# Last block of a three-block network: where its state tables are made, in which order its projections run, and which GEMMs run inside its attention

**Profiler page.** One profiled execution on the slowest core, in us unless ns is written; L12 is line 12 of the kernel. 1 busy time (PEld: TensorE's weight loads), 2 busy tenths in 40 slices (PEclk: granted clock), 3 DMA queues, 4 the chain that ended last, 5 costly groups with the idle time before them and its releaser, 6 DMA issues.

```text
span 3432.7 us, 54466 instructions
## 1 busy us (share of the span) xinstructions
PE 3296.2 (96%) x21472; PEld 2975.1 (87%) x21472; DVE 1408.5 (41%) x2165; ACT 1063.2 (31%) x1487; POOL 1280.7 (37%) x589
## 2 busy tenths in 40 slices
PE   8999989999999999999989998999998878999999
PEld 8999988898999999999989887788886666678887
DVE  4121443477521223121343487522137797452212
ACT  4222333322332224222333323422233334343222
POOL 3444432122444434444432132444442650144443
PEclk9999999999999999999999999999999986899999
DMA  4333322133333323332322133333333422133333
GB/s 130 89 89 92 89 61 51 46 94 107 96 92 92 92 85 94 92 92 88 91 63 57 49 93 109 101 98 92 97 93 92 105 63 89 37 101 92 97 92 98
DMA packets 544843, 298.64 MB, mean 87 GB/s; under 512 B 23281, under 2 KB 528625, under 8 KB 544561
## 3 DMA queue, kind: packets, MB, share of 16 engines
q1 hardware_dynamic: 514128, 258.77, 26.5%
q10 hardware_dynamic: 30560, 37.72, 3.3%
HBM read 278.36 MB, written 16.91 MB: 86 GB/s over the span
## 4 chain that ended last, share of the span: by engine, by line
PE 63%; issue 25%; DVE 5%; POOL 5%; ACT 1%; ACTq 1%; POOLq 0%; DMA 0%; DVEq 0%; SPq 0%
PE pair L567 37%; PE pair L565 26%; POOL wl L467 5%; DVE tmp L1712 1%; DVE negt L1781 0%; DVE negt L1791 0%; PE aux L590 0%; DVE top L1790 0%; DVE tmp L1710 0%; DVE rstd L1348 0%; DVE tmp L1698 0%; ACTq L1238 0%; PE aux L914 0%; DVE hT L1806 0%; DVE S5P L1712 0%
## 5 line engine op out<-in xcount | busy, mean ns | idle before, releaser
L467 POOL TENSOR_TENSOR wl<-raw,wh 128x1024 fp32r<-128x1024 f32 (+4 forms) x549 | 1220.6, 2225 | 2134.8 <-ACT wh L957 2127.6
L957 ACT ACTIVATE wh<-raw 128x1024 fp32r<-128x1024 f32 (+4 forms) x549 | 527.9, 964 | 452.0 <-DMA raw<-ffn_w_down 156.6
L1335 DVE TENSOR_TENSOR tmp<-pair,rstd 128x528 f32<-128x528 f32 (+1 forms) x222 | 155.7, 702 | 819.5 <-PE pair L567 501.4
L567 PE MATMUL pair<-xh,wh 128*128 128x264 f32 x3072 | 462.2, 290 | 18.3 <-DVE xl L1344 12.3
L567 PE MATMUL pair<-xh,wl 128*128 128x264 f32 x3072 | 446.9, 285 | 0.9 <-POOL wl L467 0.9
L567 PE MATMUL pair<-xl,wh 128*128 128x264 f32 x3072 | 447.7, 285 | 0.0
L567 PEld LDWEIGHTS pair<-xh,wh 128*128 128x128 f32 x3072 | 404.5, 190 | 26.3 <-ACT wh L957 9.4
L567 PEld LDWEIGHTS pair<-xl,wh 128*128 128x128 f32 x3072 | 404.6, 189 | 0.0
L567 PEld LDWEIGHTS pair<-xh,wl 128*128 128x128 f32 x3072 | 403.1, 189 | 1.2 <-POOL wl L467 1.2
L1354 DVE SCALAR_TENSOR_TENSOR hT<-pair,hT 128x528 f32 (+3 forms) x144 | 100.9, 701 | 486.1 <-PE pair L567 273.0
L565 PE MATMUL pair<-xh,wh 128*128 128x512 f32 x1064 | 280.2, 403 | 1.2 <-DVE R L1335 1.2
(11 more groups left out here) (314 smaller groups left out, 4023.5 us busy)
## 6 DMA issues: line engine op xcount, KB each, us to landing
raw<-ffn_w_gu SPq DMA_DIRECT2D x176, 512.0 KB, 3.8
raw<-w_in SPq DMA_DIRECT2D x103, 512.0 KB, 3.9
raw<-ffn_w_down SPq DMA_DIRECT2D x64, 512.0 KB, 3.8
raw<-ffn_w_down SPq DMA_DIRECT2D x32, 384.0 KB, 3.3
raw<-w_out SPq DMA_DIRECT2D x24, 512.0 KB, 3.8
raw<-w_ffn_gate SPq DMA_DIRECT2D x22, 512.0 KB, 3.8
raw<-w_ffn_up SPq DMA_DIRECT2D x22, 512.0 KB, 3.8
gate_scratch<-gst ACTq DMA_DIRECT2D x32, 256.0 KB, 2.2
```

The lines of the kernel that those rows point to most:

```text
L467: nc.gpsimd.tensor_tensor(wl[:, k % SPL, 0:n], raw[:, k % SPL, 0:n], wh[:, k % SPL, 0:n].bitcast(F32), ALU.subtract).then_inc(S["split_don ...
L567: mm = nc.tensor.matmul(pp[:, h, 0:th], wk, x[:, kk, t0 + h * th:t0 + (h + 1) * th], start=first, stop=last)
L957: nc.scalar.activation(wh[:, k % SPL, 0:n], raw[:, k % SPL, 0:n], ACT.Copy).then_inc(S["split_hi"], 1)
L1335: v.tensor_tensor(halves(dst, th), psum_pair(0 if alone else k, th), halves(scale, th), ALU.mult).then_inc(S["evacuated"], 1)
```

**Timings so far.**

- median of three runs: 3437.07 us (3436.99 to 3441.18)
- profiled execution: 3434.71 us, span 3432.7 us, mean granted clock 0.974
- TensorE busy: 3296.2 us, 96%
- VectorE / ScalarE / GpSimd busy: 1408.5 / 1063.2 / 1280.7 us
- granted clock by fortieths of the span: 9 everywhere, but for 8 6 8 in slices 33 to 35

**Reference program.**

```python
h = _rms(x, norm1_g)                                   # x is itself the output of rms_norm(h, final_norm)
u, q, k, v, qi, ki, wi, gates = split(h @ w_in)        # 512, 512, 64, 64, 256, 64, 4, 2048 columns
y_ssm = _s5_branch(u, A_re, A_im, log_dt, B, C, D_skip, w_glu, b_glu)
q, k, ki = _rms(q), _rms(k), _rms(ki)                  # per head of 64
y_att = _dsa_branch(q, k, v, qi, ki, wi)               # index scores choose 128 keys per query
merged = sigmoid(g_ssm) * (y_ssm @ w_proj_ssm) + sigmoid(g_att) * (y_att @ w_proj_attn)
x = x + merged @ w_out
x = x + (silu(h2 @ w_ffn_gate) * (h2 @ w_ffn_up)) @ w_ffn_down        # h2 = _rms(x)
```

**Change tried.** The state tables' scalar part (`discretise`) moves from the last block's projections into the second FFN of the layer before (`s5_tables`) and its residual (`both`), where the squares of the second norm are now summed as well. Angles are kept in turns, so that a reduction is two operations instead of six. The 13 input units run in another order (`IN2`), index scores follow two by two between them, the turning of the tables uses two PSUM banks of its own (`sb`), and ScalarE takes over copies of VectorE (`responses`). Two gate units come ahead of the four parts instead of eight, eight within them as before, and the other six in attention, in slices of two and one of a unit's eight parts of depth (`PLAN2`); GLU units and output units are sliced there as well. The gates are loaded back at step 16 instead of 4. Sigmoids become tanh with the factor 0.5 taken up later. The multiplication of hT by its gain moves into attention.

```diff
-        EARLY = 8
-        SKIP_AT, GLU_AT, PROJ_AT = 9, 15, 23
+        IN2 = (10, 11, 12, 9, 8, 0, 1, 2, 3, 4, 5, 6, 7)
+        KI, VW, K2, U0, Q0 = 2, 3, 4, 5, 9
+        EARLY = 2
+        LATE = EARLY + 8
+        MORE2 = [(U_GATE2 + g, KD) for g in range(LATE, 16)] + [(U_GLU + j, 4) for j in range(4)] + [(U_PROJ2 + m, 4) for m in range(KD)]
+        GELU_AT, GLU_AT, PROJ_AT = 9, 14, 24
+        def slices2(n):
+            if n == GELU_AT + 1:
+                return 6, 3
+            if n < GLU_AT:
+                return 2, 1
+            return (2, 2) if n < GLU_AT + 4 or n >= PROJ_AT else (0, 0)
...
+        sb = [pair[i][:, 1, :] for i in range(2)]
...
             for j in range(13 + EARLY):
                 gemm(None, U_IN2 + j, KD, (xh, xl), th,
-                     sums=(x2, SEQ) if j == 0 else None)
-                if j == 0:
-                    norm_sum(x2 + KD, SEQ)
+                     sums=((x2, SEQ), (x2, SEQ, aux67, A32)) if j == 0 else None)
...
-                if 18 <= j < 21:
-                    for x in range(4):
-                        index_scores(4 * (j - 18) + x)
+                if 5 <= j < 11:
+                    index_scores(2 * (j - 5))
+                    index_scores(2 * (j - 5) + 1)
+                if j == 8:
+                    rows_of_chunk(0)
+                if j == 9:
+                    responses(0)
...
             for b in range(4):
-                gate2(EARLY + 2 * b)
                 pe.wait_ge(S["wt_copied"], b + 1)
...
                 mm.then_inc(S["x_done"], 1)
-                gate2(EARLY + 2 * b + 1)
-                pe.wait_ge(S["mk_copied"], b + 1)
+                gate2(EARLY + 2 * b)
                 pe.wait_ge(S["z_ok"], b + 1)
                 nc.tensor.matmul(bank[2], swap, z_out, start=True, stop=True).then_inc(S["zs_done"], 1)
...
+                gate2(EARLY + 2 * b + 1)
+            def more2(n, slot):
+                for k, kt, kk in PLAN2.parts[n][slot]:
+                    if k < U_GLU:
+                        xs = (xh, xl)
+                    elif k < U_PROJ2:
+                        xs = (ah, al)
+                        pe.wait_ge(S["gl_ready"], kk + 1)
+                    else:
+                        xs = (ah[:, 4:8, :], al[:, 4:8, :])
+                        pe.wait_ge(S["yo_ready"], DEPTH * 8 + kk + 1)
+                    gemm(None, k, kt, xs, th, part=(kk,))
...
             def s5_out(n):
-                if n == 4:
+                if n == GLU_AT + 2:
                     for x in range(2):
                         act.wait_ge(gate_stored[x], (DEPTH * KD + KD) * 16)
                     act.wait_ge(S["gemm_done"], U(None, U_GLU) + SPL)
                     act.dma_start(gates2, gscr[:, :, 0:SEQ].rearrange("m p t -> p m t")).then_inc(S["gates_in"], 16)
...
+            def turns(y, t):
+                step(v.tensor_scalar(t, y, MAGIC, MAGIC, ALU.add, ALU.subtract))
+                return v.tensor_tensor(y, y, t, ALU.subtract)
...
+            def s5_tables(n):
+                if n in (2, 3, 5):
+                    next(pieces)
+            def both(m):
+                dve.wait_ge(S["norm_act"], X2 - KD + m + 1)
+                if m == 0:
+                    v.tensor_copy(tm(A32, SEQ), tm(SG, SEQ))
+                else:
+                    v.tensor_tensor(tm(A32, SEQ), tm(A32, SEQ), tm(SG, SEQ), ALU.add)
+                if 1 <= m < 5:
+                    next(pieces, None)
...
             for b in range(4):
-                step(v.tensor_tensor(x, th8[:, g8].unsqueeze(2).broadcast_to([P, 8, NCH]), cidx, ALU.mult))
-                step(reduce_angle(tmp[:, 512:1024], tmp[:, 0:512]))
...
-                for x in range(2):
-                    ins = v.tensor_copy(MK[:, 4 * x:4 * x + 4, :], bank[2 + x][0:PCH, :].rearrange("p (g r) -> p g r", g=4))
...
                 dve.wait_ge(S["st_ok"], b + 1)
-                pick(3)
+                if b < 3:
+                    angles(b + 1)
+                pick(2)
+                gates(EARLY + 2 * b + 1, EARLY + 2 * b + 2)
+                pick(4)
```

More of the change, by code:

```diff
@@ L105 @@
 PI_IN = 3.1415925
+TWO_PI_IN = 2 * PI_IN
 class Seq:
@@ L270, in build @@
[L270 to L276, removed]
@@ L277, in build @@
-        MG = S5P[:, 7424:7424 + 288].rearrange("p (g k) -> p g k", g=GRP)
-        s5c = S5P[:, 7712:7712 + 16 * GRP].rearrange("p (n g) -> p n g", n=16)
+        PT = R[:, 7168:8320].rearrange("p (n g k) -> p n g k", n=4, g=GRP)
+        MG = R[:, 8320:8608].rearrange("p (g k) -> p g k", g=GRP)
+        s5c = R[:, 8608:9120].rearrange("p (n g) -> p n g", n=16)
+        Cr, Ci, Dr, Di = (R[:, 9120 + 512 * i:9632 + 512 * i].rearrange("p (g c) -> p g c", g=GRP) for i in range(4))
+        Br, Bi = (R[:, 512 * i:512 * i + 512].rearrange("p (g c) -> p g c", g=GRP) for i in range(2))
@@ L279, in build @@
+        MK = S5P[0:PCH, 3200:4224].rearrange("p (g r) -> p g r", g=8)
+        S65 = S5P[:, 4224:4744].rearrange("p (g c) -> p g c", g=8)
+        Uc = S5P[:, 4744:6792].rearrange("p (g c) -> p g c", g=GRP)
         yT = R[:, 7168:9216].rearrange("p (j t) -> p j t", j=4)
-        glu = [R[:, 9216 + 512 * i:9728 + 512 * i] for i in range(3)]
+        glu = [R[:, o:o + 512] for o in (9216, 9728, 10240, 5120)]
         z_out = tmp[:, 2624:3136]
@@ L290, in build @@
         class Plan:
-            def __init__(self, steps, pattern, whole, silu, sig, f):
[L294 to L313, removed]
+            def __init__(self, steps, slices, units):
+                self.slices, self.units = slices, units
+                self.tiles = [(k, kt, kk) for k, kt in units for kk in range(kt)]
+                self.parts, self.done, at = [], [], 0
+                for n in range(steps):
+                    self.parts.append([])
+                    self.done.append([])
+                    for x in slices(n):
+                        self.parts[-1].append(self.tiles[at:at + x])
+                        self.done[-1].append([units.index((k, kt)) for k, kt, kk in self.tiles[at:at + x] if kk == kt - 1])
+                        at += x
+                assert at == len(self.tiles), (at, len(self.tiles))
@@ new lines, in ends @@
+            def ends(self, n, slot):
+                return self.done[n][slot]
+        class PlanHG(Plan):
+            def __init__(self, steps, pattern, whole, silu, sig, f):
+                self.silu, self.sig, self.f = silu, sig, f
+                super().__init__(steps, lambda n: (KD, sum(pattern(n))) if n in whole else pattern(n), [(U_HG + q, KD) for q in range(16)])
+        PLANS = (PlanHG(40, lambda n: ((1, 2), (1, 2), (1, 1))[n % 3] if n < 39 else (0, 0), (0, 24, 33), 23, 32, 34),
+                 PlanHG(32, lambda n: (2, 2) if n < 26 else (0, 0), (0, 16, 24), 15, 23, 25))
@@ L519, in _ @@
             tabs = [0]
-            for g in range(6):
-                split(None, U_GATE2 + g, KD)
[L522 to L528, removed]
+            ahead_of = {0: tables(0), 1: tables(1)}
+            for j in range(13):
+                split(None, U_IN2 + j, KD)
+                if j == 1:
+                    pool.wait_ge(S["coef_ok"], 1)
+                if 1 <= j < 4:
+                    next(ahead_of[0])
+                if j in (6, 8, 10):
+                    next(ahead_of[1])
+            for _ in itertools.chain(ahead_of[0], ahead_of[1]):
+                pass
+            for g in range(EARLY):
+                split(None, U_GATE2 + g, KD)
             for b in range(4):
@@ L531, in _ @@
                 split(None, U_GATE2 + EARLY + 2 * b + 1, KD)
[L532 to L537, removed]
+                if b < 2:
+                    pool.wait_ge(S["y_done"], b + 1)
+                    for _ in tables(b + 2):
+                        pass
+            for g in range(LATE, 16):
+                split(None, U_GATE2 + g, KD)
             run(None, U_GLU, [4] * 4, 1)
@@ L578, in gemm @@
                         if sums is not None and kk == kt - 1:
-                            norm_sum(*sums)
+                            for at in sums:
+                                norm_sum(*at)
                         for n in range(3):
@@ L752, in _ @@
                 v_turns(lambda j, st, sz: vT[:, j, st:st + sz], l * 10)
-                hg_at = [0]
                 def hg_slice(n, slot):
[L757 to L760, removed]
+                    for k, kt, kk in PLANS[l].parts[n][slot]:
+                        gemm(l, k, kt, (xh, xl), th, part=(kk,), alone=True)
                 pe.wait_ge(S["rope_copied"], 3 * l + 3)
@@ L854, in index_scores, with rows_of_chunk, responses @@
                                  start=True, stop=True).then_inc(S["is_done"], 1)
+            def rows_of_chunk(b):
+                pe.wait_ge(S["tab_ok"], 2 * b + 2)
+                if b >= 1:
+                    pe.wait_ge(S["mk_copied"], b)
+                for g in range(8):
+                    mm = nc.tensor.transpose(sb[g // 4][:, (g % 4) * 128:(g % 4 + 1) * 128],
```

(204 more changed lines are left out.)

378 lines of the change are left out of this document (128 added, 250 removed).

**Forecast.** TensorE was taken to bound the kernel except in the last block, from first projection to mid-attention. Savings of about 9, 20, 10 and 25 us make 64, less 6 for losses: 3379 us predicted, range 3355 to 3405.

**Outcome.** Change in run time: -0.22%.

The changed kernel takes 3429.76 us (median of 15 runs, 3419.59 to 3434.05), against 3436.15 us for the kernel before (15 runs, 3432.03 to 3441.18). The ratio is 0.9978, with a 95% interval of 0.997 to 0.9985: faster by about 6 us, where 58 were forecast. The profiled execution took 3419.99 us and is among the quickest of the 15; a second one, further down, took 3434.54 us, and 10.1 of the 14.5 us between them lie in one stretch.

A forecast was written before the change was run, and what follows sets the result against it.

The forecast's parts named there:

- layer's FFN (pieces, residual): Layer before the last block: VectorE's coefficient pieces may delay GEMMs a few us; 6 us off covers this and two other items.
- the gates' load: Attention: 4 MB load starts only at step 16, wanted at 24; with blocking coefficient pieces, the strongest way to lose, about 3450 us.
- the six steps without a GEMM: Last block's attention, steps 18 to 23: still no GEMM there; counted against the gain, within the 6 us taken off.
- second norm behind the first unit: Last block's first unit waits 9.4 us for the norm's sum of squares; squares done in the residual save about 9 us.
- index scores and first tables: Between 2700 and 2736 us they cost 11.5 idle us; moving index scores beside projections saves about 10.
- four parts: Chunk loop, 2736 to 2850 us: VectorE sets the pace; shortening its chunk saves some 6 of 28 us each, 20 in all.
- attention: First 18 steps: six gate units, GLU and output slices should bring the clock from 0.51 to full, about 25 us.
- VectorE's pieces may hold up layer GEMMs for a few us: Layer's GEMMs: coefficient pieces on VectorE may delay them a few us, within the 6 us taken off.
- the angle step's 1.45 us: Chunk loop: angle steps of 1.45 us take 17.4 us of VectorE's time; one rounding and one subtraction replace them.

**Why the prediction was right in its direction and wrong in its size.**

The forecast was 3379 us, 58 less than before; the change took off 6.4 us, outside the range. The main cause: what was moved out of the last block went under the layer's FFN, where VectorE had time on average but not at the places chosen, and TensorE lost 24 us there. With the pieces of coefficients (VectorE's work, cut up and put between the steps of the FFN) moved out of the layer's residual, and the squares and sums of the second norm left out of it, the kernel took 3399.8 us against 3434.2 us for the changed kernel beside it.

The sum, in TensorE's time by stretches, a typical execution of the changed kernel against the one before (gate units are counted where they run, at 5.56 us each; six of them, 33.4 us, moved into attention):

| | forecast | measured |
|---|---|---|
| layer's FFN (pieces, residual) | -6, with the gates' load and the six steps without a GEMM | -23.9 |
| second norm behind the first unit | +9 | -2.6 |
| index scores and first tables | +10 | +16.7 |
| four parts | +20 | +1.7 |
| attention | +25 | +11.4 (21.6 at full clock) |
| together | +58 | +3.3 |

This execution as a whole was only 0.2 us shorter than the profiled one before: 2.6 us went ahead of these stretches, in work that the change does not touch, and about half a us behind them.

- **"VectorE's pieces may hold up layer GEMMs for a few us" was the step that failed most, and the sums in the residual had no price at all.** The layer's FFN lost 23.9 us, and the second norm's 9 us went with it: 29.5 of the 54.7 us missed. The few us did not ask for the length of one block against what TensorE has in store, which is two PSUM pairs. One piece keeps VectorE for 12.6 us; TensorE stopped for 5.3 us and went on at half clock (0.54 over the next 3.6 us), 7.1 us in all. With this piece cut in two, the eight units it had held up took 44.5 us again, as before the change. In the residual each unit is a closed chain from VectorE to ScalarE and back, and TensorE needs 4.17 us per unit. With the second norm's sums in it a unit took 6.06 to 6.6 us, with a piece as well about 8. Over the layer's last eight down units the pieces alone cost 4.1 us, the sums alone 8.8, both 16.6.
- **Not foreseen at all: GpSimd's split.** This subtraction, which makes the low part of a weight, reads two SBUF operands for 1.8 to 2.7 us, and a 128x512 VectorE instruction with two SBUF operands that comes behind it ended only 0.55 us after it. Before the change VectorE's low part of the activations was ahead of it by 0.17 to 0.38 us. An added sum of 0.69 us put it behind, at a cost of 2.1 us in its unit. With the pieces out of the residual, holding the split back with one wait, with all the work still there, took the low parts from 2330 to 743 ns and the last eight down units from 42.2 to 34.9 us. The same hold makes up half of the piece of 12.6 us: three of its instructions stand behind splits and took 2.29, 2.48 and 2.49 us, where their like took 0.20 to 0.37. The Trainium skill, "SBUF — State Buffer", section "Who interferes with whom", says that a VectorE instruction with two SBUF inputs contends with a GpSimd instruction that reads SBUF. By that rule, the trace agrees: the low part, which reads two, took 2.86 us behind a split and 0.75 ahead of one.
- **The second norm's 9 us were not gained**, though its chain of squares and sums was moved as foreseen: the residual itself became later by more, and the first unit waited 9.0 us for its last low part. In the kernel before, the second unit of the last block started 17.5 us after the first. With the sums left out and the pieces moved it was 7.3 us; with all the work in place, the pieces moved and the split held back, it was 13.6 us, so 3.9 of the 9 us were gained there.
- **The four parts: VectorE's time was read as TensorE's.** VectorE fell from 98.0 to 77.9 us in them, the 20 forecast, but it then waited 20.6 us for gate units of TensorE. (The forecast's own 6 us in each of four parts add up to 24, not 20.) Less the gate units inside, the loop took 70.0 us before (108.9 - 7 x 5.56) and 68.3 after (112.8 - 8 x 5.56). A busy share of 0.9 had been taken for the pace; by the two traces, the chain through TensorE, ScalarE and the low parts of the weights was nearly as long. No run tests this. New waits: 5.7 us for GpSimd's low parts, queued behind tables, and 5.6 for the states. Nor was the angle step's 1.45 us its own length: six of the twelve took 0.69 us, and the other six 1.54 to 2.80, beside GpSimd's tables. This is the same hold, in the kernel before.
- **Index scores beside the projections** and what else left this stretch gave more than the 10 us forecast, 16.7 us. VectorE is busy for 76.2 us in it instead of 124.4, as the coefficients' work went too; no run parts the two.
- **Attention: the mechanism was right, the size depends on the clock.** The first steps now carry GEMM slices and mostly run at full clock (0.99 from 2839.5 to 2867 us, where early attention had 0.51 before). But one stop of 6.7 us was added, and 6.8 us at 0.52 after it. TensorE waits there for the first row maximum, and VectorE has more of the selection to do first (8.4 us from the start of the last gate unit's evacuation to the row maximum). A copy of the mask is part of it; it took 2.37 us, behind a split, where one of its size took 0.35 before. That is about 2.0 us of the stop. The six steps without GEMM, which the prediction named, ran at full clock in one execution (15.8 us) and at 0.63 in another (22.5 us).
- The gates' late load was named as a danger and was none: neither TensorE nor VectorE waits for it in either trace of the changed kernel.

So the forecast's last block held in part: with the residual free of the added work it was 38 us shorter than before from the first unit to the output GEMM (407.8 against 445.8) in an execution that lost the clock in the six steps, and 48.6 (397.2) in one that kept it, with the long piece cut in two as well. The forecast had 64.

**What to carry to other kernels.**

When work goes into the idle time of another engine, compare the longest block of it with what the waiting engine has in store, and not busy shares. Where GpSimd and VectorE both work from SBUF, look at which comes first in the cycle: a small instruction added in front can push one behind the other, and a wait that holds the long one back may cost less than it saves. Work taken from a saturated engine shortens a loop only down to the next chain, so follow that chain before counting the gain (the four parts suggest this; no run tests it). And where a group's mean is a price in the sum, look at its single instructions: the mean can mix held ones with free ones.

**What the runs showed of the hardware that was not expected.**

The hold goes by order and reaches short instructions, and not only those with two SBUF operands: a TENSOR_SCALAR on 128x32, which reads one tensor, took 1.81 us where its like takes 0.2. VectorE and GpSimd of the changed kernel, around 2556 us:

```profile
2555.40 0.21 DVE L1801 TENSOR_TENSOR R<-R 128x32 f32<-128x32 f32 x1
2555.65 1.81 DVE L1802 TENSOR_SCALAR R<-R 128x32 f32<-128x32 f32 x1
2557.49 0.21 DVE L1803 TENSOR_TENSOR R<-R 128x32 f32<-128x32 f32 x1
...
2555.58 1.84 POOL L474 TENSOR_TENSOR wl<-raw,wh 128x768 fp32r<-128x768 f32 x1 [1.60 <-ACT wh L973]
```

The 1.81 us end 0.04 us after the split. In the kernel before, the same angle steps are held beside GpSimd's tables in one part, and free in another:

```profile
2765.16 2.00 POOL L508 TENSOR_TENSOR R<-S5P 128x1024 f32<-128x1024 f32 x1
2765.40 6.72 DVE L1712 SCALAR_TENSOR_TENSOR tmp<-tmp 128x512 f32<-128x512 f32 x3
...
2826.22 2.14 DVE L1712 SCALAR_TENSOR_TENSOR tmp<-tmp 128x512 f32<-128x512 f32 x3
```

An instruction with one operand in PSUM and one in SBUF was not held: the residual's addition took 0.69 us inside a split before the change.

TensorE's clock in a sparse stretch is not a property of the program alone: the same 75 matmuls of the six attention steps without a GEMM got 1.00 in one execution and 0.63 in another, after 18 us in which TensorE was busy throughout at 1.00 in both. With what follows, the step from the GLU to the output GEMM took 106 or 116 us. Of the seven traces with the changed attention, four show 106 and three 116, and the changed kernel's runs spread over 14 us where those of the kernel before spread over 9.
